# Every weight conversion from the last gate group on gets its own place in VectorE's and ScalarE's programs

**Profile.** The page is one execution under the profiler, slowest core; times in us unless marked ns, Lnnn a source line. Parts: engine busy times, 40 slices in busy tenths (PEclk is TensorE's granted clock), DMA queues, the critical chain, the costliest instruction groups (busy, mean ns, idle before and its releaser), DMA issues.

```text
span 249.1 us, 3756 instructions; the slowest of 8 cores (245.1 to 249.1 us)
## 1 busy us (share of the span) xinstructions
PE 228.0 (92%) x1418; PEld 171.1 (69%) x1418; DVE 165.0 (66%) x297; ACT 130.2 (52%) x196; POOL 38.0 (15%) x52
## 2 busy tenths in 40 slices
PE   7697999988999999989999999997999994996994
PEld 5487949945986969676969969964672652553573
DVE  1586997987435714740385868649975499779762
ACT  3768278326325512842371267553974395392821
POOL 2031179200000018494000000000000030000000
PEclk9999999999999999999999999999988999799599
DMA  4997859999903837999989978967557259995001
GB/s 99 293 267 269 238 154 277 178 217 304 323 18 120 251 137 182 285 225 168 184 146 294 330 282 243 313 216 213 208 170 244 95 150 282 353 203 150 0 1 42
DMA packets 17302, 50.60 MB, mean 203 GB/s; under 512 B 4689, under 2 KB 4949, under 8 KB 17140
## 3 DMA queue, kind: packets, MB, share of 16 engines
q1 hardware_dynamic: 14836, 43.12, 59.2%
q0 software_dynamic: 2160, 7.21, 12.6%
q10 hardware_dynamic: 288, 0.04, 0.1%
HBM read 49.38 MB, written 3.32 MB: 212 GB/s over the span
## 4 chain that ended last, share of the span: by engine, by line
PE 56%; DVE 23%; ACT 7%; issue 5%; DMA 4%; SPq 3%; DVEq 0%; ACTq 0%
PE pj L606 41%; DVE w_lo L1144 11%; ACT w_hi L962 4%; DMA xT<-in_xT 4%; SPq L468 3%; PE tr L835 2%; PE tr L943 2%; PE sc L796 1%; PE tr L772 1%; PE sc L795 1%; PE tr L784 1%; DVE probT L1292 1%; PE tr L816 1%; PE tr L619 1%; PE sc L806 1%
## 5 line engine op out<-in xcount | busy, mean ns | idle before, releaser
L1144 DVE TENSOR_TENSOR w_lo<-w_raw,w_hi 128x1024 fp32r<-128x1024 f32 x75 | 89.3, 1220 | 27.0 <-ACT w_hi L962 26.8
L962 ACT ACTIVATE w_hi<-w_raw 128x1024 fp32r<-128x1024 f32 x75 | 76.6, 1051 | 26.3 <-PE pj L606 22.2
L606 PE MATMUL pj<-h_hi,w_hi 128*128 128x258 f32 (+2 forms) x224 | 64.3, 287 | 1.1 <-DVE w_lo L1174 1.1
L606 PE MATMUL pj<-h_hi,w_lo 128*128 128x258 f32 (+2 forms) x224 | 63.1, 282 | 0.0
L606 PE MATMUL pj<-h_lo,w_hi 128*128 128x258 f32 (+2 forms) x224 | 62.8, 281 | 0.0
L606 PEld LDWEIGHTS pj<-h_hi,w_hi 128*128 128x128 f32 x224 | 42.4, 189 | 4.1 <-issue 1.5
L606 PEld LDWEIGHTS pj<-h_lo,w_hi 128*128 128x128 f32 x224 | 42.6, 190 | 0.0
L606 PEld LDWEIGHTS pj<-h_hi,w_lo 128*128 128x128 f32 x224 | 42.5, 190 | 0.0
L606 PE MATMUL pj<-w_hi,h_hi 128*66 128x512 f32 x72 | 28.9, 402 | 1.0 <-DVE w_lo L1144 1.0
L606 PE MATMUL pj<-w_hi,h_lo 128*66 128x512 f32 x72 | 28.3, 394 | 0.0
L606 PE MATMUL pj<-w_lo,h_hi 128*66 128x512 f32 x72 | 28.3, 392 | 0.0
(11 more groups left out here) (299 smaller groups left out, 323.1 us busy)
## 6 DMA issues: line engine op xcount, KB each, us to landing
w_raw<-in_w SPq DMA_DIRECT2D x75, 512.0 KB, 7.0
xT<-in_xT SPq DMA_DIRECT2D x8, 257.0 KB, 7.5
out_buf<-in_buf POOLq DMA_DIRECT2D x6, 256.0 KB, 11.8
out_buf<-in_buf POOLq DMA_DIRECT2D x3, 254.0 KB, 12.6
toep<-gen_dram POOLq DMA_DIRECT2D x4, 176.0 KB, 9.1
w_raw<-in_w SPq DMA_DIRECT2D x2, 256.0 KB, 6.9
kv_buf<-in_buf POOLq DMA_DIRECT2D x2, 256.0 KB, 6.7
x_own<-in_xo POOLq DMA_DIRECT2D x1, 264.0 KB, 5.7
```

The costliest lines, as they stand in the source:

```text
L606: ins = mm(out, lhs[a], rhs[b], start=first and i == 0, stop=last and i == 2)
L962: af(hi_of(n)[:, :], raw(n)[:, :], ACT.Copy).then_inc(S["hi"], 1)
L1144: V.tensor_tensor(lo_of(n)[:, :], raw(n)[:, :], hi_of(n)[:, :].bitcast(F32), ALU.subtract).then_inc(S["lo_v"], 1)
```

**Starting point.**

| stage | tiles | what it is |
|---|---|---|
| G3 | 48 to 51 | last gate group |
| br0, br1 | 52, 53, 54 and 55, 56, 57 | the branch products, left and right half of the columns |
| tm0, tm1 | - | `merged` turned to channels, left and right half (TensorE transposes) |
| out0, out1 | 58 to 61 and 62 to 65 | product with w_out; job `outa` ends with 63, `outb` with 65 |
| ple | 66, 67 | p @ w_ple |
| tx0, tx1 | - | the new x turned to channels |
| fin0, fin1 | 68 to 71 and 72 to 75 | product with the last gate's weights |

**Task.**

```python
u_a = (o_A * silu(zA)) @ w_br_a ; u_b = (o_B * silu(zB)) @ w_br_b
merged = sigmoid(gA) * u_a + sigmoid(gB) * u_b
x = x + rmsnorm(merged @ w_out, g_post)
x = x + sigmoid(x @ w_ple_gate) * rmsnorm(p_i @ w_ple, g_ple)
```

**Patch.** VectorE's and ScalarE's conversions of tiles 56 to 75 are no longer placed by a rule but by a list of marks (stage, tile of the stage, how many), one list for each engine. With the lists some small steps move in VectorE's program too:

- `branches` is cut in two: `branch_a` (first product) now stands ahead of the stage's third tile, together with the rest of it behind it, so both halves come before conversions that used to stand ahead of them.
- `tm0`'s low part moves from ahead of tile 57 with conversions 62 to 64 ahead of it, to right behind low part 61.
- the first half of the post norm's work (`tail_base`, first product with `g_post`) stands ahead of tile 64 of out1, and low part 69 behind it.
- low parts 70, 71, 72 move from ahead of the post norm to behind `tx1`; the second product with `g_post` moves ahead of the reciprocal.
- low parts 73, 74, 75 keep their place behind the last norm.

On ScalarE one conversion moves: high part 73 stood behind the last norm's steps and the load of the Sigmoid table, and now stands ahead of the transposed x (`m_hi`). TensorE's, GpSimd's and SyncE's programs keep their order.

```diff
-        if t < TILE0["G3"]:
-            return min(t + 5, LONG_WAIT[0] - 1)
-        if t < TILE0["ple"]:
-            return t + 7
-        return TILE0["ple"] + 6 if t < TILE0["fin0"] else TILES - 1
-
-    return [t for t in range(upto(n - 1) + 1, upto(n) + 1) if t not in LONG_WAIT]
+        return min(t + 5, LONG_WAIT[0] - 1)
+
+    if n >= TILE0["G3"]:
+        return LATE[engine].get(n, ())
+    return range(upto(n - 1) + 1, upto(n) + 1)
+
+def late_plan(marks):
+
+    plan, t = {}, LONG_WAIT[-1] + 1
+    for s, i, count in marks:
+        plan[TILE0[s] + i] = range(t, t + count)
+        t += count
+    return plan, t
+
+
+LATE = {}
+LATE["ACT"], LAST_HI = late_plan([("G3", 1, 1), ("G3", 2, 1), ("G3", 3, 1), ("br0", 0, 1), ("br0", 1, 1), ("br0", 2, 1), ("br1", 0, 1), ("br1", 1, 1),
+                                  ("br1", 2, 1), ("out0", 0, 1), ("out0", 1, 1), ("out0", 2, 1), ("out0", 3, 1), ("out1", 0, 1), ("out1", 1, 1),
+                                  ("out1", 2, 1), ("out1", 3, 1), ("ple", 0, 1), ("fin0", 0, 2)])
+LATE["DVE"], MID_LO = late_plan([("G3", 1, 1), ("G3", 2, 1), ("G3", 3, 1), ("br0", 0, 1), ("br0", 1, 1), ("br1", 0, 1), ("br1", 2, 1), ("out0", 0, 1),
+                                 ("out0", 1, 1), ("out0", 2, 2), ("out0", 3, 1), ("out1", 0, 1), ("out1", 3, 1)])
+LATE["POOL"] = {}
...
-            def tail_root(k, summed, done):
+            def second_half():
+
+                free(V.tensor_tensor(part_b[:, GRP:D], written(dve, "outb")[0:OWN, :], g_post[:, GRP:D], ALU.mult), "outb")
+
+            def tail_root(k, summed, done, meanwhile=None):
...
                 link(V.tensor_scalar(half, v, -0.5, None, ALU.mult))
+                if meanwhile:
+                    meanwhile()
...
-            def branches(s):
+            def branch_a(s):
...
-                ja, jb = JOBS_OF[s]
+                ja = JOBS_OF[s][0]
...
                 free(V.tensor_tensor(merged[:, cs], gates[:, 2 * i, :], written(dve, ja)[0:OWN, :], ALU.mult), ja)
+
+            def branches(s):
+
+                i = int(s[2])
+                cs = slice(i * GRP, (i + 1) * GRP)
+                ja, jb = JOBS_OF[s]
                 free(V.tensor_tensor(part_b[:, cs], gates[:, 2 * i + 1, :], written(dve, jb)[0:OWN, :], ALU.mult), jb)
...
+                    if s in ("br0", "br1") and i == 2:
+                        branch_a(s)
+                    if s == "out0" and i == 1:
+                        low_own("tm1")
...
-                    if s == "br1" and i == 2:
+                    if s == "br1" and i == 0:
                         low_own("tm0")
-                        branches(s)
-                    if s == "out0" and i == 1:
-                        low_own("tm1")
+                    if s == "out1" and i == 2:
+                        dve.wait_ge(S["gpost"], 32)
+                        dve.wait_ge(S["xo"], 32)
+                        tail_base(0, S["sqy"])
+                        free(V.tensor_tensor(part_b[:, 0:GRP], written(dve, "outa")[0:OWN, :], g_post[:, 0:GRP], ALU.mult), "outa")
...
-                elif s == "br0":
+                elif s[:2] == "br":
                     branches(s)
                 elif s[:2] in ("tm", "tx"):
                     if s[1] == "x":
                         low_own(s)
+                    if s == "tx1":
+                        for n in range(MID_LO, MID_LO + 3):
+                            lo_part(n)
                     if s == "tm1":
...
                 elif s == "out1":
-                    dve.wait_ge(S["gpost"], 32)
-                    dve.wait_ge(S["xo"], 32)
-                    tail_base(0, S["sqy"])
-                    free(V.tensor_tensor(part_b[:, 0:GRP], written(dve, "outa")[0:OWN, :], g_post[:, 0:GRP], ALU.mult), "outa")
-                    y = tail_root(0, S["sqy"], S["rt_y"])
-                    free(V.tensor_tensor(part_b[:, GRP:D], written(dve, "outb")[0:OWN, :], g_post[:, GRP:D], ALU.mult), "outb")
+                    y = tail_root(0, S["sqy"], S["rt_y"], second_half)
...
+                    for n in range(MID_LO + 3, TILES):
+                        lo_part(n)
```

**Effect.** Run time went down by 1.4%.

The changed kernel takes **248.27 us** (median of 12 runs) beside 251.23 us of the kernel before (12 runs in the same session): ratio **0.986**, 95% interval 0.984 to 0.989. The profiled execution took 247.13 us, beside 250.86 before; its slowest core is now 6, with a span of 245.3. In some executions the cores of one die run over 1% longer than those of the other at a lower clock, and these are left out of all ratios and mean spans here; the profiled execution of the changed kernel is one of them by this rule (medians of 241.2 us at a clock of 0.986 and 244.0 us at 0.976), that of its repetition e5 is not and shows the same stages up to ple's end.

The account below looks back on a forecast made before the run. Bound: the tail on core 5, where TensorE waits three times for VectorE and then runs at a slower clock. Sum: -1.14 - 2.21 - 1.57 + 0.2 + 1.05 = -3.67 on 250.86, 247.2 us; range 245.0 to 249.7.

Parts of the forecast that it names:

- `merged`, -1.14: TensorE's wait before the transposes of `merged`: goes once low part 61 no longer stands ahead, 1.14 us.
- `m_lo`, -2.21: TensorE's wait for `m_lo`'s flag before out0: nearly gone, out0 starts 2.21 us earlier beyond the 1.14.
- The clock, -1.57: Tiles 58 and 59 in out0: 12 products at full clock take 2.78 us instead of 4.35.
- the second half of `merged`, +0.2: Transposes of `merged`'s second half: a conversion inside makes it ready at 211.41, wanted at 211.23, 0.2 us lost.
- The line of loads: SyncE's late loads share one line, so tile 72, issued 2.5 us later, still lands at 222.2.
- The rival by which latency goes with the issue: Late loads: each keeps its 12.2 us, tile 72 lands at 224.7, gain only 1.1, 249.7 us; chance 0.15.
- what holds the new x: Before the x transposes: ScalarE's second sum, behind high part 72 and tile 72's load, sets x at 225.63.
- +1.05 for a longer wait: TensorE's wait ahead of the new x: 3.5 us instead of 2.42, giving back about 1.05 of 4.7.
- 3 or more as a sign of being right: A wait of TensorE ahead of the x transposes of 3 us or more would show the prediction right.
- fin0 at 7.70: fin0's 24 products: the slow clock stays, so they take 7.70 us again.
- The wait that I named for a full clock (tile 73, 0.9): Behind fin0: at full clock the products of tile 73 are wanted at 6.9, low part 73 done at 7.8.
- High part 73 ahead of `m_hi`: On ScalarE before the x products: high part 73 done at 225.5, `m_hi` wanted at 227.2, 1.7 us of cover.

Follow-up runs that it names:

- e5: The changed kernel itself once more, unchanged, as a control on another chip: 248.66 us, ratio 0.990 to the kernel before.
- e7: The kernel before, with eight small products that add nothing put between tile 57 and the wait for `m_lo`: 249.54 us, ratio 0.993.
- e2: The changed kernel with branches, `m_lo` and marks of low parts 61 to 68 as before, keeping the norm's part: 249.67 us, ratio 0.991 to the kernel before.
- e3: The changed kernel with each of ScalarE's squares put one conversion earlier: 246.89 us, ratio 0.979 to the kernel before.
- e8: The changed kernel with squares ahead of high parts 70 and 71, high parts 72 and 73 behind `m_hi`, low part 69 behind `tx1`: 245.04 us, ratio 0.974.
- e11: e8 with low part 69 back where the change put it, so three low parts stand ahead of the last norm: 244.87 us, ratio 0.969.
- e9: e8 with two small extra products ahead of the x transposes and two behind them: 244.56 us, ratio 0.973 to the kernel before.
- e12: e11 with the four small extra products of e9: 245.13 us, ratio 0.970 to the kernel before.
- e10: e9 with low part 73 ahead of the last norm too: 246.81 us, ratio 0.981 to the kernel before.

**Why the prediction was right, and where it was not.**

Forecast 247.2 us on 250.86; the profiled execution took 247.13, and the measured ratio makes 3.4 us (2.7 to 4.1) of the forecast 3.66. The terms ahead of ple's end hold; the one for the new x was wrong in its cause and in its size, and the total hides that.

- **`merged`, -1.14:** the wait is gone from the trace, as worked out. **`m_lo`, -2.21:** out0 stands 2.26 nearer to the transposes on the mean of the cores.
- **The clock, -1.57, and the second half of `merged`, +0.2:** out0 to ple's end is 1.31 shorter; the transposes of tm1 on core 6 start 0.23 behind the start that twelve products at full clock would give (211.90 against 208.89 + 2.78). Together -1.34, and e7 gives the clock's share by itself, 1.56.
- **The line of loads:** tile 72 was taken to land at 222.2 whatever its issue; it landed at 221.4. The rival by which latency goes with the issue falls: 7.9 us and not 12.2. The rule of the Trainium skill, "DMA: Bandwidth & Descriptors", section "Queues, rings and completion order", that each DMA engine consumes a ring's descriptors in ring order, agrees with this trace: what is issued later has less ahead of it.
- **The step that failed in its cause: what holds the new x.** The prediction named the second sum, behind high part 72. On core 6 it was there 0.45 us sooner than needed (223.21 for 223.66); the first sum, then base, product and low part 69 came last. That sum stood behind three loads for which ScalarE had waited: 0.50 for tile 69, 0.20 for tile 70 and 0.45 for tile 71. I had looked only at the order of the sums and not at VectorE, which idles for the first one and has 1.14 of low part 69 still ahead. With no load in the way this order costs a wait of 1.28 (core 7, and e2); with both squares sooner it is 0.54 (e3, e8).
- **The term that was mis-sized: +1.05 for a longer wait.** The wait was to be 3.5 us, and 3 or more as a sign of being right; it is 2.79 on core 6 and 2.32 in the mean (1.28 to 3.20), 0.10 less than before. That the total fits so well is in part luck. From core 5 before to core 6 after it is made up of -0.64 (where tm0 starts), -2.26 (to out0), -1.31 (to ple's end), +0.38 (x wait), -0.09 (to fin0) and +0.20 (to the end), together -3.72: the wait grew 0.67 less than forecast, and the start, where the -1.14 should stand, has only -0.64, because core 6 stands later than core 5 did. Over many executions it is the evenness that pays: the mean core gains 4.6 to 5.4 and the slowest 2.7 to 3.8. The cores used to wait 2.42 for VectorE, each the same; now each waits for its own loads. The 1.05 stood for an equal delay on all, and was paid as unevenness; with the loads out of the way (e8) the slowest is 2.3 above the mean again.
- **fin0 at 7.70:** 7.08 in the mean from fin0 to fin1, 7.98 on core 6, 6.67 on the best. The wait that I named for a full clock (tile 73, 0.9) is another one: the accumulator behind the last norm, 6.10 from fin0's start with three low parts ahead of it.
- **High part 73 ahead of `m_hi`:** harmless as expected on core 6; it ended at 224.5 and `m_hi` started at 226.88, released by the transposes.

**What to carry to other kernels.**

Where an engine runs its program in order, a small step that others wait for goes ahead of any conversion that itself waits for a load; look then for the next such pair, since here it was not the last sum but the first. When a common wait is taken away, look at all cores: the mean may gain more than the slowest, and the rest is had by making every core wait for the same thing again. A wait that the profile calls "issue" can be one for an accumulator's reader: compare its end with the steps that read from it, over several kernels.

**What the runs showed that was not expected.**

A load's time to landing depended on the line in front of it and not on the load: 5.0 us for one issued at 199.9 on core 5 of the kernel before, 12.2 and 13.3 ten us later, and 7.9 and 9.1 for those two tiles once they were issued 3.5 to 4 us later.

The same program with the same x wait of 0.54 or 0.55 met both levels of the clock in fin0: in e8 seven cores ran at a mean of 0.76 there and one at 1.00; of the six cores of e11 with that wait four and two. What tells them apart is open. Four small products, 1.24 us of TensorE's time around the x transposes, kept it at 1.00 on all 16 cores of e9 and e12, and an idle time of 1.14 ahead of fin1 didn't lower it (e9), while one of 2.25 did on four cores of eight (e10).
